# Seven-product blocks in the FFN input projections of a float32 encoder layer

**Profile.** One profiled execution on the slowest core, in us unless ns is written; L12 is line 12 of the kernel. 1 busy time (PEld: TensorE's weight loads), 2 busy tenths in 40 slices (PEclk: granted clock), 3 DMA queues, 4 the chain that ended last, 5 costly groups with the idle time before them and its releaser, 6 DMA issues.

```text
span 1877.5 us, 24029 instructions
## 1 busy us (share of the span) xinstructions
PE 1861.2 (99%) x8408; PEld 1540.0 (82%) x8408; DVE 976.0 (52%) x1132; ACT 867.8 (46%) x972; POOL 36.6 (2%) x52
## 2 busy tenths in 40 slices
PE   8999999999999999999999999999999999999998
PEld 6888888888888888888888888888888888888886
DVE  5544455455445554555478655444455454544444
ACT  6444444444434444444445445444444444434443
POOL 2000000000000000000000000000000000000000
PEclk9999999999999999999999999999999999999999
DMA  7666666666655556556645456666666666655553
GB/s 227 207 188 189 189 190 189 190 190 181 193 191 190 188 188 199 173 177 201 191 141 151 160 187 190 192 190 188 188 188 186 190 188 189 191 191 192 195 195 135
DMA packets 180563, 350.06 MB, mean 186 GB/s; under 512 B 10848, under 2 KB 11040, under 8 KB 180256
## 3 DMA queue, kind: packets, MB, share of 16 engines
q1 hardware_dynamic: 179952, 348.17, 60.1%
q0 software_dynamic: 432, 1.18, 0.2%
q10 hardware_dynamic: 128, 0.03, 0.0%
HBM read 347.24 MB, written 2.10 MB: 186 GB/s over the span
## 4 chain that ended last, share of the span: by engine, by line
PE 99%; DVE 0%; DMA 0%; ACT 0%; issue 0%; DVEq 0%; ACTq 0%
PE acc L316 95%; PE aux L345 2%; PE aux L503 1%; PE aux L454 0%; PE aux L491 0%; DMA h<-in_x_dram 0%; PE aux L489 0%; PE aux L505 0%; PE aux L493 0%; DVE w_lo L827 0%; ACT h L808 0%; DVE u_lo L847 0%; ACT u_hi L572 0%; ACT scratch L594 0%; DVE tile L1155 0%
## 5 line engine op out<-in xcount | busy, mean ns | idle before, releaser
L827 DVE TENSOR_TENSOR w_lo<-raw,w_hi 128x1024 fp32r<-128x1024 f32 x656 | 801.0, 1226 | 738.9 <-ACT w_hi L554 731.8
L554 ACT ACTIVATE w_hi<-raw 128x1024 fp32r<-128x1024 f32 x656 | 691.2, 1059 | 708.9 <-PE acc L316 706.5
L316 PE MATMUL acc<-w_hi,u_hi 128*128 128x512 f32 x1792 | 705.8, 394 | 2.4 <-DVE w_lo L827 2.4
L316 PE MATMUL acc<-w_hi,u_lo 128*128 128x512 f32 x1792 | 698.9, 390 | 0.0
L316 PE MATMUL acc<-w_lo,u_hi 128*128 128x512 f32 x1792 | 698.2, 390 | 0.0
L316 PEld LDWEIGHTS acc<-w_hi,u_lo 128*128 128x128 f32 x1792 | 336.7, 188 | 71.2
L316 PEld LDWEIGHTS acc<-w_hi,u_hi 128*128 128x128 f32 x1792 | 337.0, 188 | 70.5 <-issue 2.8
L316 PEld LDWEIGHTS acc<-w_lo,u_hi 128*128 128x128 f32 x1792 | 337.2, 188 | 67.9
L316 PE MATMUL acc<-w_hi,g_hi 128*128 128x512 f32 x704 | 274.9, 390 | 0.0
L316 PE MATMUL acc<-w_hi,g_lo 128*128 128x512 f32 x704 | 274.0, 389 | 0.0
L316 PE MATMUL acc<-w_lo,g_hi 128*128 128x512 f32 x704 | 273.9, 389 | 0.0
(11 more groups left out here) (121 smaller groups left out, 501.0 us busy)
## 6 DMA issues: line engine op xcount, KB each, us to landing
raw<-in_ffn_w_in_dram SPq DMA_DIRECT2D x352, 512.0 KB, 3.8
raw<-in_ffn_w_out_dram SPq DMA_DIRECT2D x176, 512.0 KB, 3.7
raw<-in_a_w_in_dram SPq DMA_DIRECT2D x96, 512.0 KB, 4.1
raw<-in_a_w_out_dram SPq DMA_DIRECT2D x32, 512.0 KB, 4.2
h<-in_x_dram SPq DMA_DIRECT2D x4, 512.0 KB, 8.7
final_gain<-in_final_norm_dram POOLq DMA_DIRECT2D x1, 1024.0 KB, 4.6
out_dram<-h SPq DMA_DIRECT2D x1, 1024.0 KB, 3.9
out_dram<-h SPq DMA_DIRECT2D x2, 512.0 KB, 3.1
```

What stands on the lines that cost most here:

```text
L316: mm = nc.tensor.matmul(acc[:, TT * (c % 2) + t, :], s[:, k, tok], w[:, ring, kk, :], start=(k == 0 and n == 0), stop=(k == GK * granules ...
L554: nc.scalar.activation(w_hi[:, n % RING], raw[:, n % RING], ACT.Copy)\
L827: nc.vector.tensor_tensor(w_lo[:, n % RING], raw[:, n % RING], w_hi[:, n % RING].bitcast(F32), ALU.subtract)\
```

**Old kernel.**

| what | value |
|---|---|
| time, median of 3 (lowest to highest) | 1880.37 us (1879.67 to 1880.82) |
| the profiled execution | time 1879.61 us, span 1877.5 us, granted clock 0.999 |
| TensorE matmul busy | 1861.2 us, 99% of the span, 8408 instructions |
| VectorE busy | 976.0 us, 52%, 1132 instructions |
| ScalarE busy | 867.8 us, 46%, 972 instructions |
| DMA | 347.24 MB read, mean 186 GB/s |

**Reference program.**

```python
def swiglu_ffn(x, g, w_in, w_out):
    a, b = jnp.split(rmsnorm(x, g) @ w_in, 2, axis=-1)
    return (jax.nn.silu(a) * b) @ w_out
...
    for i in range(DEPTH):
        h = h + FFN_RESIDUAL_WEIGHT * swiglu_ffn(h, ffn_norm[i, 0], ffn_w_in[i, 0], ffn_w_out[i, 0])
        u = rmsnorm(h, mix_norm[i])
        ...
        y = mlstm_mixer(u, a_w_in[j], a_b_if[j], a_head_norm[j], a_w_out[j])
        h = h + y
        h = h + FFN_RESIDUAL_WEIGHT * swiglu_ffn(h, ffn_norm[i, 1], ffn_w_in[i, 1], ffn_w_out[i, 1])
    return rmsnorm(h, final_norm)
```

**Modification.** In both FFN input projections, chunk pairs 2 to 11 are computed otherwise (the first pair stays). A group is one such pair; its 16 k blocks form 8 pairs (k, k + 8). A plain unit still takes eight block products for one k pair, of 512 columns each and three matmuls each. A seven unit takes seven, in the manner of Strassen and Winograd, with 2 x 2 blocks: two token blocks by two k blocks, two k blocks by columns of a and of b. It needs sums of activation blocks (made once for each FFN: s_hi, s_lo, d_hi, d_lo) and sums of weight blocks (`mixed`, made on VectorE by `mix_weights`, three operations for each seven unit). A group has five plain and three seven units. Seven PSUM banks hold products; VectorE joins them to a and b in five `drain` operations, and the SiLU reads the joined a in SBUF. The weights go through three slots of four blocks instead of four rings of two. The hidden block is kept in float32 and split at the start of the output projection, block by block. The loads move the same bytes, 512 KB a load. The gate weights of the mixer are loaded and split later than before.

```diff
-                with pe.Fori(0, NF - 1) as j:
-                    run(c + 1, g + GD, 2 * GD * j, 0, GD, GD, u_hi, u_lo)
-                    pe.wait_ge(silu_ready, SILUS[i] + 1 + j)
-                    chunk_turn(c + 2, g + 2 * GD, GD, u_hi, u_lo, r, gm=2 * GD * j, rm=j)
...
-                with dve.Fori(0, NF - 1) as j:
-                    split(g + GD, 2, 8 + 3, 2 * GD * j)
-                    gate_hidden(i, c + 1, g + 2 * GD, r, SILUS[i] + 1, gm=2 * GD * j, rm=j)
...
+UNITS = (("plain", 3), ("seven", 0), ("plain", 4), ("seven", 1), ("plain", 5), ("seven", 2),
+         ("plain", 6), ("plain", 7))
+SEVENS, PLAINS = 3, 5
+FIRST_ITEM = (0, 1, 3, 4, 6, 7, 9, 10)
+ITEMS = 11
+SLOTS = 3
+DRAINS = 5
...
+            g32 = pp("g32", [P, KF, SEQ])
+            mixed = pp("mixed", [P, 4, COLS])
+            s_hi = pp("s_hi", [P, 4, SEVENS, P], F32R)
+            s_lo = pp("s_lo", [P, 4, SEVENS, P], F32R)
+            d_hi = pp("d_hi", [P, 2, PLAINS, P], F32R)
+            d_lo = pp("d_lo", [P, 2, PLAINS, P], F32R)
+            raw_more = pp("raw_more", [P, 4, COLS])
+            w_hi_more = pp("w_hi_more", [P, 4, COLS], F32R)
+            w_lo_more = pp("w_lo_more", [P, 4, COLS], F32R)
...
+            def product(bank, side_hi, side_lo, wide_hi, wide_lo, start, stop):
+                nc.tensor.matmul(bank, side_hi, wide_hi, start=start, stop=False)
+                nc.tensor.matmul(bank, side_hi, wide_lo, start=False, stop=False)
+                return nc.tensor.matmul(bank, side_lo, wide_hi, start=False, stop=stop)
...
+            def plain_unit(i, group, u, k):
+                n = item(group, u)
+                hi, lo = hi_slots[n % SLOTS], lo_slots[n % SLOTS]
+                first, last = u == 0, u == len(UNITS) - 1
+                done = DRAINS * (GROUPS * i + group)
+                if first and group:
+                    pe.wait_ge(drained, done - 2)
+                elif first:
+                    pe.wait_ge(silu_ready, SILUS[i] + 1)
+                pe.wait_ge(pair_low, halves(i, n) + 1)
+                for b, kk in enumerate((k, k + HALF_K)):
+                    for bank, tok in ((p2, T0), (p4, T1)):
+                        mm = product(bank, u_hi[:, kk, tok], u_lo[:, kk, tok], hi[:, b], lo[:, b],
+                                     first and b == 0, last and b == 1)
+                mm.then_inc(pair_used, 1)
+                if first and group:
+                    pe.wait_ge(drained, done)
+                elif first and i == 0:
+                    pe.wait_ge(gains_ready, 2)
+                pe.wait_ge(pair_low, halves(i, n) + 2)
+                for b, kk in enumerate((k, k + HALF_K)):
+                    mm = product(p5, u_hi[:, kk, T1], u_lo[:, kk, T1], hi[:, 2 + b], lo[:, 2 + b],
+                                 first and b == 0, last and b == 1)
+                if last:
+                    mm.then_inc(right_summed, 1)
+                for b in range(2):
+                    mm = product(p3, d_hi[:, b, k - SEVENS], d_lo[:, b, k - SEVENS], hi[:, 2 + b],
+                                 lo[:, 2 + b], first and b == 0, last and b == 1)
+                mm.then_inc(pair_used, 1)
...
+            def seven_unit(i, group, u, k):
+                n = item(group, u)
+                hi, lo = hi_slots[n % SLOTS], lo_slots[n % SLOTS]
+                first, last = k == 0, k == SEVENS - 1
+                pe.wait_ge(pair_low, halves(i, n) + 2)
+                product(p1, u_hi[:, k, T0], u_lo[:, k, T0], hi[:, 0], lo[:, 0], first, last)
+                product(p2, u_hi[:, k + HALF_K, T0], u_lo[:, k + HALF_K, T0], hi[:, 1], lo[:, 1],
+                        False, False).then_inc(pair_used, 1)
+                product(p3, s_hi[:, 3, k], s_lo[:, 3, k], hi[:, 2], lo[:, 2], False, False)\
+                    .then_inc(pair_used, 1)
+                hi, lo = hi_slots[(n + 1) % SLOTS], lo_slots[(n + 1) % SLOTS]
+                if first and group == 0:
+                    pe.wait_ge(tile_ready, R_HID[i] - R_HID1 + 1)
+                pe.wait_ge(pair_low, halves(i, n + 1) + 1)
+                product(p5, s_hi[:, 0, k], s_lo[:, 0, k], hi[:, 0], lo[:, 0], False, False)
+                product(p7, s_hi[:, 2, k], s_lo[:, 2, k], hi[:, 1], lo[:, 1], first, last)\
+                    .then_inc(pair_used, 1)
+                pe.wait_ge(pair_low, halves(i, n + 1) + 2)
+                product(p6, s_hi[:, 1, k], s_lo[:, 1, k], hi[:, 2], lo[:, 2], first, last)
+                product(p4, u_hi[:, k + HALF_K, T1], u_lo[:, k + HALF_K, T1], hi[:, 3], lo[:, 3],
+                        False, False).then_inc(pair_used, 1)
...
+            def ffn_in_rest(i):
+                c, g = C_FFN[i], G_FFN[i]
+                run(c + 1, g + GD, 0, 0, GD, GD, u_hi, u_lo)
+                pe.wait_ge(sides_low, 2 * i + 2)
+                for group in range(GROUPS):
+                    for u, (kind, k) in enumerate(UNITS):
+                        if kind == "plain":
+                            plain_unit(i, group, u, k)
+                        else:
+                            seven_unit(i, group, u, k)
+                        if u == 1 or u == 2:
+                            turn_hidden(i, group, u - 1)
+            def ffn_out_first(i):
+                c, g = C_FFN_OUT[i], G_FFN_OUT[i]
+                pe.wait_ge(drained, DRAINS * GROUPS * (i + 1) - 2)
+                for b in range(BLOCKS):
+                    pe.wait_ge(hidden_low, BLOCKS * i + b + 1)
+                    run(c, g, 0, 2 * b, 2 * b + 2, GF, g_hi, g_lo)
+                    if b < 2:
+                        turn_hidden(i, NF - 1, b)
...
+            def silu(i, group):
+                act.wait_ge(drained, DRAINS * (GROUPS * i + group) + 3)
+                for t in range(TT):
+                    last = nc.scalar.activation(tile[:, t, :], tile[:, t, :], ACT.Silu,
+                                                scale=rstd[:, 2 * i, t:t + 1])
+                last.then_inc(silu_ready, 1)
...
+            def high_straight(i, group, u):
+                n, unit = item(group, u), len(UNITS) * group + u
+                act.wait_ge(left_landed[unit % SLOTS], landings(i, unit))
+                act.wait_ge(right_landed[unit % SLOTS], landings(i, unit))
+                free(i, n, 1)
+                nc.scalar.activation(hi_slots[n % SLOTS][:, 0:3], raw_slots[unit % SLOTS][:, 0:3], ACT.Copy)\
+                    .then_inc(pair_high, 2)
...
+                for group in range(GROUPS):
+                    if group == 0:
+                        high_plain(i, group, 0, 0)
+                        high_plain(i, group, 0, 1)
+                    high_straight(i, group, 1)
+                    high_mixed(i, group, 1, 0)
+                    if group:
+                        silu(i, group - 1)
+                    high_mixed(i, group, 1, 1)
+                    high_plain(i, group, 2, 0)
+                    high_plain(i, group, 2, 1)
+                    high_straight(i, group, 3)
+                    keep_hidden(i, group, 0)
+                    high_mixed(i, group, 3, 0)
+                    high_mixed(i, group, 3, 1)
+                    high_plain(i, group, 4, 0)
+                    high_plain(i, group, 4, 1)
+                    keep_hidden(i, group, 1)
+                    high_straight(i, group, 5)
+                    high_mixed(i, group, 5, 0)
+                    high_mixed(i, group, 5, 1)
+                    high_plain(i, group, 6, 0)
+                    high_plain(i, group, 6, 1)
+                    keep_first(i, group)
+                    high_plain(i, group, 7, 0)
+                    high_plain(i, group, 7, 1)
+                    if group < GROUPS - 1:
+                        high_plain(i, group + 1, 0, 0)
+                        high_plain(i, group + 1, 0, 1)
...
+            def high_hidden(i, b):
+                act.wait_ge(hidden_kept, 2 * (NF * i + b) + 2)
+                act.wait_ge(pair_used, PAIR_HALVES * (i + 1) - (0 if b > 1 else 4))
+                nc.scalar.activation(g_hi[:, 4 * b:4 * b + 4], g32[:, 4 * b:4 * b + 4], ACT.Copy)\
+                    .then_inc(hidden_high, 1)
...
+            def mix_weights(i, group, u):
+                unit, s = len(UNITS) * group + u, SEVENS * (GROUPS * i + group) + UNITS[u][1]
+                src = raw_slots[unit % SLOTS]
+                if group == 0 and UNITS[u][1] == 0:
+                    dve.wait_ge(sides_low, 2 * i + 2)
+                else:
+                    pg, pu = (group, u - 2) if UNITS[u][1] else (group - 1, 5)
+                    dve.wait_ge(pair_low, halves(i, item(pg, pu) + 2))
+                dve.wait_ge(left_landed[unit % SLOTS], landings(i, unit))
+                dve.wait_ge(right_landed[unit % SLOTS], landings(i, unit))
+                nc.vector.tensor_tensor(mixed[:, 0:2], src[:, 0:3:2], src[:, 3:4].to_broadcast([P, 2, COLS]),
+                                        ALU.subtract).then_inc(mixed_ready, 1)
```

(230 more changed lines are left out.)

296 lines of the change are left out of this document (188 added, 108 removed).

**After the run.** The edit hardly moved the run time (-0.23%).

The changed kernel takes 1876.03 us, the median of 15 runs, where the kernel before takes 1880.12 us: a ratio of 0.9977 (95% interval 0.9969 to 0.9985). All runs but one lie between 1874.32 and 1878.22 us; one took 10584.67 us and is left out of the ratio. The forecast was 1846 us. Of the 40 us that the removed matmuls were forecast to be worth, 4 arrived.

A forecast was written before the change was run, and what follows sets the result against it. TensorE was taken to bound the kernel: 1880.4 us less 40.0 us for removed matmuls, plus 6 us (4 us of boundary stalls, 2 us for both FFNs' beginnings and ends), gives 1846.4 us; range 1838 to 1866 us.

The forecast's parts named there:

- TensorE bounds the kernel: In the input projection TensorE sets the time: the chain that ended last is 99% PE, and it stays the bound.
- nine matmuls fewer in a group: Three seven units each drop three matmuls: 2.0 us a group, 40.0 us over 20 groups.
- the 42.4 forecast: Length forecast for one group of the input projection, in us, against 44.4 us for an old chunk pair.
- the time without new stalls: Whole kernel with 180 matmuls fewer and nothing else on TensorE changed in number: 1840.4 us.
- VectorE has room for its new work: VectorE's splits, sums, drains and gating take 38.6 us in a group of 42.4 us, 91%, so they fit.
- the term for stalls: At each group's boundary TensorE loses 0.2 us because VectorE's work comes barely in time: 4 us in all.
- The place: Stalls were expected at the boundary between groups, where VectorE's slack was called thin.
- the two told: At the boundary: the next group's second half waits for all five drains; the third unit's weights come behind other work.
- The table loads around the SiLU: At the group's boundary, 1.28 us each, in the SiLU ahead of the third unit's weights.
- The two microseconds for the FFNs' beginnings and ends: An added 2 us in all for the start and end of both FFNs.
- The rival: VectorE's order, waiting for ScalarE and its own sums, makes groups 45.5 us, ending near 1902 us; slower got 0.07.
- within 0.2%: Outcome for the whole kernel: a time within 0.2% of the kernel before, chance 0.02.

**Why the prediction was wrong.**

The main cause of the measured outcome: at each of the 18 boundaries between groups TensorE stood for the drain of its two left PSUM banks, which came late in VectorE's order: at the boundary read closely some 2.6 us late, behind 7.9 us of work that had itself been held up for 2.33 us by a load. A group took 44.14 to 44.53 us where its matmuls and transposes need 42.45, so nearly all of the gain was given back. With the sums of weight blocks moved behind the two next plain splits and the two drains among them, so that VectorE works while the load is under way, the kernel took 1841.5 us; with the order kept and only the wait for that load taken away (the sums made from weights already there), 1841.2 us. Both are 34 to 35 us under the 1876.0 us of the change, which is 18 times 1.9 us.

Point by point:

- That TensorE bounds the kernel, and that nine matmuls fewer in a group are worth 2.0 us, 40 us in all, was right. (The 0.222 us for each had the shorter transposes averaged in; matmuls alone start 0.227 us apart, and nine of them are 2.04 us.) Without the boundary wait a group took 42.45 us for the 42.4 forecast, and the kernel 1841.2 to 1841.5 us for the 1840.4 forecast as the time without new stalls.
- That VectorE has room for its new work was right: 38.6 us in a group were estimated, and with the sums moved, so without the boundary wait, its busy time of 262.35 us in 300 makes 37.1 us in a group of 42.45. It wasn't full in the change either, with 83% of the time busy.
- The step that failed was the term for stalls, "0.2 us of stall on a group", from work that was said to come "within about half a microsecond" of its time. It measured 1.9 us, some 34 us in all for the 4 us that were put down. The estimate went by the durations of operations alone; no wait for a load stands in it. The trace shows a load whose buffer came free at 177.67, issued at once, and used at 182.91; VectorE's order has the sums that need it ahead of two splits that don't, so all behind them moved with it. Loads did take longer than before the change (4.7 us in the median from issue to landing, for 3.8), but they take 4.8 us in the run at 1841.5 us too, so longer loads alone don't cost TensorE's time. Why they took longer was not tried.
- The place was half right. The boundary was named, but with other waits: of the two told, the second half's wait for all five drains cost about 0.2 us, and the third unit's weights made TensorE wait at no boundary (they did come late once the three drains were put ahead of them, at 1849.4 us). The wait that cost most, 1.3 us, was for the drain that frees the two banks of the next group's first half, and it wasn't counted.
- The table loads around the SiLU (1.28 us each) were counted on that path. They are gone there: the SiLU's line had 20 of them before, and its two lines have 2 in all after, one for each FFN. That this is because the loop is now written out was not tried.
- The two microseconds for the FFNs' beginnings and ends were a little too much: the 1841.2 to 1841.5 us with every boundary clean leave about 1 us over the 1840.4.
- The rival, that VectorE's order becomes the bound with a group at 45.5 us and the kernel slower, was half right and got 7%. It had the order; but the waits it named were for ScalarE and for VectorE's own sums, and the one measured was for a load. Its size was 3.1 us a group, and 1.9 were measured. Weighed against the 2.0 us of gain, such a wait ends near no change: the measured 0.23% faster (0.15 to 0.31%) lies at the border of "within 0.2%", which got 2%.

The Trainium skill, Perfetto Trace Analysis, Optimization Strategy (under Identifying Performance Opportunities), says that the same gap repeating on the engine that should be full can mean too little buffer space for the next tile. By that, one would look for a fourth buffer of weights or for spare PSUM banks. This case's trace agrees that the gap repeats (18 waits) and that the late load waited for its buffer; but with the same three buffers and another order the gap was gone, at 1841.5 us. Neither more weight buffers nor more banks were tried.

**What to carry to other kernels.**

A busy share tells whether an engine can do its work, not whether it does the urgent part in time: here VectorE was 83% busy, and TensorE still waited at every boundary. For an engine that takes its instructions in order, walk back from each instruction that another engine waits for, to the last one before it that itself waits for something, and add up what lies between, with the time from a buffer's release to the landing of its next load. Put what waits for a load behind what doesn't, and count the wait against the gain per period: 1.9 us were small in a group of 44 and yet all but 0.1 of what the group had gained.

**What the runs showed of the hardware.**

- From a buffer's release to VectorE's first use of its next contents passed 5.2 us (177.67 to 182.91) for two loads of 512 KB each, issued 0.4 us apart. The Trainium skill, SBUF — State Buffer, The DMA setup-cost knee, gives a roughly fixed 2 us for every transfer whatever its size; no run here tells that part from the rest of the 5.2 us.
- VectorE's operations of 1024 columns, 1.21 to 1.22 us each in the records, start 1.13 us apart when they follow each other directly (187.97 and 189.10, 190.77 and 191.90). A sum of durations so overstates what a queue of them needs, here by 8%. The three sums of weight blocks, each of which waits for the one before, don't overlap: the first takes 1.22 us, and the second starts 1.26 us after it (182.91 and 184.17).
